# Feed-forward layers: output low halves on VectorE, GpSimd's subtractions moved within the step, the first block step one pair later, the last outputs column by column

### What is the reference?

```python
D_MODEL, SEQ, D_FF = 1024, 512, 2816
...
def swiglu_ffn(h, w1, w3, w2):
    return (jax.nn.silu(h @ w1) * (h @ w3)) @ w2
...
# first block: mixer, then feed-forward layer 0
x = x + gt2[:, None, :] * swiglu(modulate(rmsnorm(x, g_ffn[l]), sh2, sc2), w_ffn_in[l], w_ffn_out[l])
...
# second block: a mixer and a feed-forward layer, twice (feed-forward layers 1 and 2)
h = h + mix
h = h + swiglu_ffn(rmsnorm_2(h, norm_ffn_g[layer]), ffn_w1[layer], ffn_w3[layer], ffn_w2[layer])
...
return rmsnorm_2(h, final_g)
```

### What does the change do?

In each of the three feed-forward layers:

- The low halves of the output weights (`out_low`) are made by VectorE; GpSimd made them before.
- GpSimd's subtractions of a step stand at another place in its list. The two for the pair's own second blocks come after the wait for `form_kept`, ScalarE's copy of the step's fourth block product; then follow, after the pair's gate tile is done, the low half of a sum for the next step, and the low half of a first block for the step after the next.
- Pair (2, 0), the first block step, becomes a plain pair with four output tiles behind it (`last_plain`); block steps start with pair (2, 1), 17 in a layer for 18.
- The last outputs go column by column: `older` and `newer` alternate per output tile; before, four tiles took one operand each before the next operand was read. `dve_resid` adds one column ahead of the split (`lag`).
- In a step VectorE's joins, sums and output additions, and ScalarE's copies, change places. The DMA order of the weights follows.

The core of the diff (cut: index helpers, DMA order, the waits of `form` on TensorE, and renamed conditions):

```diff
@@ -42,8 +42,10 @@
 SCORE_BANKS_LAST = (0, 4, 1, 0, 4, 1, 0)
 ROUNDS = FC // 2
 FIRST_FORM = 2
-FORM_STEPS = 2 * (ROUNDS - FIRST_FORM)
+FORM_STEPS = 2 * (ROUNDS - FIRST_FORM) - 1
 OUT_ROUNDS = ROUNDS - FIRST_FORM
+OUT_HALVES = 2 * OUT_ROUNDS + 1
...
+def blocked(r, p):
+
+    return (r, p) > (FIRST_FORM, 0)
+
...
@@ -478,28 +521,24 @@
 
             q = Q_FFI[e]
...
-            def out_low(o, i):
-
-                pool.wait_ge(S["out_hi_done"], 2 * (OUT_ROUNDS * e + o) + i + 1)
-                pool.tensor_tensor(out_lo[i][:, :], out_raw[i][:, :], out_hi[i][:, :].bitcast(F32), ALU.subtract)\
-                    .then_inc(S["out_lo_done"], 1)
-
             pool_rounds(pool, q, q + FIRST_FORM)
-            first_form(FIRST_FORM, 0)
-            third_sum_low(FIRST_FORM, 0)
-            out_low(0, 0)
+            for s in (0, 1):
+                pool_lo(pool, s, q + FIRST_FORM)
+            first_low(FIRST_FORM, 1)
+            first_sum_low(FIRST_FORM, 1)
+            first_low(FIRST_FORM + 1, 0)
...
                 for p in range(2):
+                    if not blocked(r, p):
+                        continue
                     i = form_step(e, r, p)
-                    final = (r, p) == (ROUNDS - 1, 1)
-                    nr, np_ = (r, 1) if p == 0 else (r + 1, 0)
-                    if not final:
-                        first_form(nr, np_)
                     pool.wait_ge(S["form_sum"], 5 * i + 5)
+                    pool.wait_ge(S["form_kept"], 3 * i + 3)
                     pool.wait_ge(hi_done[2 * p], q + r + 1)
                     pool.tensor_tensor(f_lo[p][0], w_12[p], f_hi[p][0].bitcast(F32), ALU.subtract).then_inc(lo_done[2 * p], 1)
                     pool.wait_ge(hi_done[2 * p + 1], q + r + 1)
                     pool.tensor_tensor(f_lo[p][2], w_22[p], f_hi[p][2].bitcast(F32), ALU.subtract)\
                         .then_inc(lo_done[2 * p + 1], 1)
-                    if final:
-                        for s in range(4):
-                            pool_lo(pool, s, q + ROUNDS)
-                        continue
-                    third_sum_low(nr, np_)
-                    out_low(nr - FIRST_FORM, np_)
+                    if following(r, p)[0] < ROUNDS:
+                        pool.wait_ge(unit_done[2 * p], q + r + 1)
+                        first_sum_low(*following(r, p))
+                    if r + 1 < ROUNDS:
+                        first_low(r + 1, p)
+                    else:
+                        for s in (2 * p, 2 * p + 1):
...
+
+            def last_plain():
+
+                pe.wait_ge(S["ffn_val"], pair_no(e, FIRST_FORM - 1, 0) + 1)
+                for s in (0, 1):
+                    pe_unit(pe, s, s, Q_FFI[e] + FIRST_FORM, h_hi, h_lo)
+                for n in range(4):
+                    out(0, n)
...
@@ -1181,25 +1234,56 @@
             def last_outputs():
 
                 q = Q_FFI[e] + ROUNDS
-                for half in range(2):
+
+                def older(n):
+                    if n == 0:
+                        pe.wait_ge(S["ffn_lo"], pair_no(e, ROUNDS - 2, 1) + 1)
+                        pe.wait_ge(lo_done[0], q + 1)
+                    elif n == 4:
+                        pe.wait_ge(S["out_lo_done"], out_half(e, OUT_ROUNDS, 0) + 1)
+                    pe.wait_ge(S["out_add"], 8 * OUT_ROUNDS * (e + 1) - 3 + min(n, 3))
+                    hi, lo = (w_hi[0], w_lo[0]) if n < 4 else (out_hi[0], out_lo[0])
+                    mm = out_tiles(LAST_BANKS[n], n, ROUNDS - 2, hi, lo, True, False)
+                    if n == 3:
+                        mm.then_inc(unit_done[0], 1)
+
+                def newer(n):
+                    if n == 0:
+                        pe.wait_ge(S["ffn_lo"], pair_no(e, ROUNDS - 1, 1) + 1)
+                        pe.wait_ge(lo_done[1], q + 1)
+                    bank = LAST_BANKS[n]
+                    if n < 4:
+                        mm = out_tiles(bank, n, ROUNDS - 1, w_hi[1], w_lo[1], False, True)
+                        mm.then_inc(*((unit_done[1], 1) if n == 3 else (S["out_unit"], 1)))
+                        return
+                    w = slice(n % 4 * P, n % 4 * P + P)
                     for t in range(2):
-                        s, r = 2 * t + half, ROUNDS - 2 + t
-                        pe.wait_ge(lo_done[s], q + 1)
-                        pe.wait_ge(S["ffn_lo"], pair_no(e, r, 1) + 1)
-                        for n in range(4 * half, 4 * half + 4):
-                            if half == t == 0:
-                                pe.wait_ge(S["out_add"], 8 * OUT_ROUNDS * (e + 1) - 3 + n)
-                            mm = out_tiles(LAST_BANKS[n], n, r, w_hi[s], w_lo[s], t == 0, t == 1)
-                            if n % 4 == 3:
-                                mm.then_inc(unit_done[s], 1)
-                            elif t == 1:
-                                mm.then_inc(S["out_unit"], 1)
+                        g, s = gu_at(ROUNDS - 1, t), 2 + t
+                        if n == 4:
+                            pe.wait_ge(lo_done[s], q + 1)
+                        pe.matmul(ps[:, bank, :], w_lo[s][:, w], gu_hi[:, g, :], start=False, stop=False)
+                        pe.matmul(ps[:, bank, :], w_hi[s][:, w], gu_lo[:, g, :], start=False, stop=False)
+                        mm = pe.matmul(ps[:, bank, :], w_hi[s][:, w], gu_hi[:, g, :], start=False, stop=(t == 1))
+                        if n == 7:
+                            mm.then_inc(unit_done[s], 1)
+                        elif t == 1:
+                            mm.then_inc(S["out_unit"], 1)
+
+                older(0)
+                older(1)
...
             first()
             hidden(1, h_ready(pe, h_base + KC) if e == 0 else None)
+            last_plain()
             for r in range(FIRST_FORM, ROUNDS):
                 for p in range(2):
-                    form(r, p)
+                    if blocked(r, p):
+                        form(r, p)
...
@@ -1780,13 +1864,13 @@
 
                 act.wait_ge(raw_full[2 * p], 16 * (q + r) + 16)
                 act.wait_ge(unit_done[2 * p], q + r)
-                act.wait_ge(unit_done[2 * p + 1], q + r)
                 act.activation(f_hi[p][0], w_11[p], ACT.Copy).then_inc(S["form_high"], 1)
...
 
+            def last_plain():
+
+                first_form(FIRST_FORM, 1)
+                sums_1_3(FIRST_FORM, 1)
+                sum_2(FIRST_FORM, 1)
+                gate(0, FIRST_FORM)
+                first_form(FIRST_FORM + 1, 0)
+                gated(0, FIRST_FORM)
+                out_high(0, 1)
+
...
@@ -1846,34 +1932,37 @@
                 act.wait_ge(S["side_mm"], 2 + 4 * i + 2)
                 act.wait_ge(S["form_sum"], 5 * i + 5)
                 act.activation(f_hi[p][1], w_x[p][:, :], ACT.Copy).then_inc(S["form_kept"], 1)
+                if not final:
+                    sums_1_3(*after)
                 act.wait_ge(S["side_mm"], 2 + 4 * i + 3)
                 act.wait_ge(raw_full[2 * p + 1], 16 * (q + r) + 16)
                 act.activation(f_hi[p][2], w_22[p], ACT.Copy).then_inc(hi_done[2 * p + 1], 1)
                 if not final:
-                    sums_1_3(nr, np_)
+                    sum_2(*after)
                 act.wait_ge(S["side_mm"], 2 + 4 * i + 4)
                 wait_former(act, S["joined"], 5 * i)
                 act.activation(p_five[:, :], ps[:, C22, 0:HT], ACT.Copy).then_inc(S["form_kept"], 1)
-                if final:
-                    for s in (0, 1):
-                        act_hi(act, s, q + ROUNDS)
-                else:
-                    sum_2(nr, np_)
-                    out_high(nr - FIRST_FORM, np_)
+                out_high(after[0] - FIRST_FORM, after[1])
                 gate(p, r)
+                if r + 1 < ROUNDS:
+                    first_form(r + 1, p)
                 gated(p, r)
+                if r + 1 == ROUNDS:
+                    for s in (2 * p, 2 * p + 1):
+                        act_hi(act, s, q + ROUNDS, D if p == 0 else D // 2)
 
             if e:
+                terms(0)
                 act_rms(act, i)
             for r in range(FIRST_FORM):
                 hidden(r)
+            last_plain()
             for r in range(FIRST_FORM, ROUNDS):
                 for p in range(2):
-                    form(r, p)
-            for s in (2, 3):
-                act_hi(act, s, q + ROUNDS)
+                    if blocked(r, p):
+                        form(r, p)
             n = q + ROUNDS + 1
-            ahead = [[(0, n)], [], [], [], [(2, n), (1, n)], [], [], [], [(3, n)]]
+            ahead = [[], [], [], [], [(0, n), (1, n)], [], [], [], [(2, n), (3, n)]]
...
@@ -2346,12 +2435,16 @@
             return lambda n: (unit_done[n % 4], q0 + n // 4 + 1)
 
         def dve_resid(dve, i, done, bank, gate=None, source=None, h_base=None, gain=None,
-                      twice=False, parts=None, last=False):
+                      twice=False, parts=None, last=False, lag=0):
 
...
-            for n in range(KC):
```

(178 more changed lines are left out.)

40 lines of the change are left out of this document (16 added, 24 removed).

### What does the profiler show before the change?

How to read it: one execution, slowest core, us unless ns; L and a number is a source line. 1 busy time by engine, 2 the same in 40 slices (tenths; PEclk the granted TensorE clock), 3 DMA queues, 4 the chain that set the end, 5 groups by cost and what they waited for, 6 DMA issues and landing times.

```text
span 2180.6 us, 33691 instructions
## 1 busy us (share of the span) xinstructions
PE 2116.7 (97%) x12685; PEld 1817.0 (83%) x12685; DVE 1581.9 (73%) x2250; ACT 1013.7 (46%) x1685; POOL 982.2 (45%) x541
## 2 busy tenths in 40 slices
PE   8999999999997999998999999999999999999997
PEld 6888888888886999996777988887888887998886
DVE  3216555634479888867968999995788877999994
ACT  3415555733254444444564344344666754434433
POOL 3332233344344655543854556553333333655552
PEclk9999999999999999999999999999999999999999
DMA  7221222265622333332132323323222222332321
GB/s 304 78 68 49 78 77 78 70 239 173 227 92 73 112 96 108 97 98 92 30 107 68 116 87 98 106 78 97 78 78 77 68 68 78 101 103 88 102 93 58
DMA packets 59554, 217.31 MB, mean 100 GB/s; under 512 B 6624, under 2 KB 7776, under 8 KB 58272
## 3 DMA queue, kind: packets, MB, share of 16 engines
q1 hardware_dynamic: 59424, 215.54, 31.1%
HBM read 213.42 MB, written 2.10 MB: 99 GB/s over the span
## 4 chain that ended last, share of the span: by engine, by line
PE 60%; DVE 22%; issue 11%; ACT 6%; DMA 1%; SPq 0%; DVEq 0%; ACTq 0%
PE ps L665 11%; PE ps L666 10%; PE ps L667 10%; DVE x L2340 3%; PE ps L1111 3%; PE ps L1113 3%; PE ps L1112 3%; DVE w_raw L2491 3%; PE ps L1126 2%; PE ps L1127 2%; PE ps L1128 2%; DVE w_raw L2498 2%; DVE w_lo L2504 1%; DVE fval L2427 1%; ACT sa L1764 1%
## 5 line engine op out<-in xcount | busy, mean ns | idle before, releaser
L469 POOL TENSOR_TENSOR w_lo<-w_raw,w_hi 128x1024 fp32r<-128x1024 f32 x184 | 448.7, 2459 | 666.5 <-ACT w_hi L1450 665.6
L665 PE MATMUL ps<-h_hi,w_lo 128*128 128x512 f32 x960 | 391.7, 408 | 11.2 <-DVE h_lo L2334 9.7
L666 PE MATMUL ps<-h_lo,w_hi 128*128 128x512 f32 x960 | 376.7, 392 | 0.0
L667 PE MATMUL ps<-h_hi,w_hi 128*128 128x512 f32 x960 | 376.3, 392 | 0.0
L1450 ACT ACTIVATE w_hi<-w_raw 128x1024 fp32r<-128x1024 f32 x184 | 189.3, 1051 | 165.2 <-PE ps L667 84.8
L1111 PE MATMUL ps<-ht_hi,w_lo 128*128 128x256 f32 x864 | 245.7, 284 | 0.0
L1112 PE MATMUL ps<-ht_lo,w_hi 128*128 128x256 f32 x864 | 245.4, 284 | 0.0
L1113 PE MATMUL ps<-ht_hi,w_hi 128*128 128x256 f32 x864 | 245.3, 284 | 0.0
L665 PEld LDWEIGHTS ps<-h_hi,w_lo 128*128 128x128 f32 x960 | 181.6, 189 | 59.8 <-DVE h_lo L2334 11.7
L1111 PE MATMUL ps<-h_hi,w_lo 128*128 128x256 f32 x648 | 189.8, 293 | 30.3 <-DVE fval L2435 11.5
L667 PEld LDWEIGHTS ps<-h_hi,w_hi 128*128 128x128 f32 x960 | 181.6, 189 | 39.1
(11 more groups left out here) (467 smaller groups left out, 4944.9 us busy)
## 6 DMA issues: line engine op xcount, KB each, us to landing
w_raw<-in_w_ffn_in SPq DMA_DIRECT2D x132, 512.0 KB, 3.7
out_raw<-in_w_ffn_out SPq DMA_DIRECT2D x54, 512.0 KB, 5.9
w_raw<-in_w_hg SPq DMA_DIRECT2D x40, 512.0 KB, 4.0
w_raw<-in_w_conv_gate SPq DMA_DIRECT2D x32, 512.0 KB, 3.8
w_raw<-in_w_merge SPq DMA_DIRECT2D x32, 512.0 KB, 4.6
ada_w<-in_w_ada SPq DMA_DIRECT2D x32, 512.0 KB, 4.7
w_raw<-in_w_cp SPq DMA_DIRECT2D x20, 512.0 KB, 3.9
w_raw<-in_w_qkv SPq DMA_DIRECT2D x16, 512.0 KB, 3.9
```

The lines of the kernel that those rows point to most:

```text
L469: pool.tensor_tensor(w_lo[s][:, 0:n], raw[s][:, 0:n], w_hi[s][:, 0:n].bitcast(F32), ALU.subtract).then_inc(lo_done[s], 1)
L665: pe.matmul(out, wl, hi, start=first, stop=False)
L666: pe.matmul(out, wh, lo, start=False, stop=False)
L667: return pe.matmul(out, wh, hi, start=False, stop=last)
```

### What were the times without the change?

| | before |
|---|---|
| time, median of 3 runs (range) | 2181.15 us (2180.93 to 2182.8) |
| time of the profiled execution | 2182.3 us |
| its span | 2180.6 us |
| mean granted TensorE clock | 0.989 |
| busy, share of the span: PE | 2116.7 us, 97% |
| PEld (weight loads) | 1817.0 us, 83% |
| DVE (VectorE) | 1581.9 us, 73% |
| ACT (ScalarE) | 1013.7 us, 46% |
| POOL (GpSimd) | 982.2 us, 45% |
| chain that ended last | PE 60%, DVE 22%, issue 11%, ACT 6%, DMA 1% |

### Faster or slower?

New time over old: 0.9759, so faster.

| | before | after |
|---|---|---|
| time, median (range) | 2181.04 us (2179.81 to 2182.8), 4 runs | 2128.24 us (2127.01 to 2131.36), 4 runs |
| ratio to before, 95% interval | | 0.9759 [0.9743, 0.9776] |
| span of the profiled execution | 2180.6 us | 2127.1 us |
| mean granted clock | 0.989 | 0.995 |

A forecast was written before the change was run, and what follows sets the result against it. TensorE bounds the feed-forward layers, with VectorE holding it back a little in layers 1 and 2; 20 + 9 + 8 + 5 - 4 - 5 + 5 = 38 us faster gives 2143 us, range 2127 to 2161 us.

The forecast's parts named there:

- the start of layer 0: At layer 0's first step, the plain pair needs no sums and fills most of TensorE's gap: 9 us faster.
- the starts of layers 1 and 2: Before the first block steps of layers 1 and 2, the plain pair fills TensorE's gap: 8 us faster together.
- GpSimd's later place: GpSimd's second-block low halves, after a copy, come only just ahead of TensorE's need: 0.1 us in 51 steps, 5 us slower.
- the last outputs: Column by column outputs halve the 9.7 us of waits for the split: 5 us faster.
- VectorE's collisions with GpSimd in the block steps of layers 1 and 2: Moving GpSimd's output subtraction brings these layers near layer 0's pace: about 0.6 us in 34 steps, 20 us faster.
- 5 us for the clock: Clock regained after the shorter gaps: 5 us faster.
- The plain pair's price: A plain pair has 24,576 columns for 21,504: 1.4 us each, 4 us slower in three layers.
- strongest way to end slower: TensorE waits 1.5 us for GpSimd's late work in each of 51 steps: 77 us, about 2215 us; slower had chance 0.05.

### Why was the prediction right, and why the gain was larger?

The kernel before took 2181.04 us and the changed one 2128.24 us. The prediction was 2143 us, with a range of 2127 to 2161 us: the direction and the mechanism in the steps were right, the gain was 53 us for 38, and the time lies 1 us above the low end of the range. That it lies inside is in part luck: the start of layer 0 gave some 5 us less than forecast, while three other terms (the starts of layers 1 and 2, GpSimd's later place, the last outputs) gave more. With layer 0 as forecast the time would have been near 2123 us. The terms, one by one.

**The main cause: VectorE's collisions with GpSimd in the block steps of layers 1 and 2, 20 to 22 us (predicted 20).** The prediction was that GpSimd's output subtraction stretches VectorE's work, and that with it gone the steps would be 0.6 us shorter; its own rows showed 0.8 us. A step has matmuls for 15.56 us, but took 16.30 us, in 28 of the 34 steps. VectorE was busy 15.5 us of it, 4.9 us of that lost beside GpSimd: 2.90, 1.78, 1.45 and 1.45 us for four instructions that take 0.68 us when GpSimd isn't running. The one of 2.90 us, the fourth sum of weight blocks, stood ahead of the scaling of the gate, for which TensorE's weight loads waited 0.73 us at the start of the next step, 21.2 us in all. The end of a stretched instruction shows the mechanism: GpSimd's subtraction ran from 1348.81 to 1351.39 us, and VectorE's sum, started at 1349.03 us, ended at 1351.93 us, some 0.5 us behind it. VectorE stood until GpSimd was through. Instructions with one operand in PSUM (the `ps` tiles that TensorE writes; the others here lie in SBUF) weren't touched: an addition to `x` took 0.69 us while GpSimd subtracted. The Trainium skill (SBUF — State Buffer, Who interferes with whom) states this rule, that a VectorE instruction with two SBUF inputs contends with a GpSimd instruction that reads SBUF, that one with at most one SBUF input (outside the two-port modes) does not, and that the loser blocks fully; by these durations, the trace agrees.

The move of the output subtraction alone, in the kernel before, took 19.7 us off (2161.96 us), with all steps but a layer's first at 15.56 us. But the move was not needed for it. In the changed kernel with that subtraction back on GpSimd the steps stayed at 15.56 us (2131.57 us), and in the kernel before, two VectorE instructions exchanged, so that the gate is scaled ahead of the fourth sum, took 20.3 us off (2161.35 us). The prediction priced only the work moved, 1.3 us added to VectorE and 2.2 us of standing taken away. What it didn't see is that the collisions kept each other up: VectorE came late, so its next sums fell beside GpSimd's subtractions again. Layer 0 before, without the scaling, had the same 2.2 us collision on another instruction (2.89 us for 0.68), and still kept 15.56 us a step:

```profile
865.97 2.89 DVE L2506 TENSOR_TENSOR w_lo<-w_raw,w_hi 128x512 fp32r<-128x512 f32 x1
868.78 0.68 DVE L2508 TENSOR_TENSOR w_x<-w_raw 128x512 f32<-128x512 f32 x1
...
865.55 2.75 POOL L496 TENSOR_TENSOR out_lo<-out_raw,out_hi 128x1024 fp32r<-128x1024 f32 x1
```

Layer 2 before shows the drift. Its steps took 18.33, then 15.56 three times, then 16.17 and 16.30 us. In the second to the sixth of them VectorE began the stretched sum of 1.78 us 2.9, 3.1, 3.4, 4.3 and 4.4 us after TensorE's first matmul of the step: it fell behind while TensorE still kept its pace, and from 3.4 us on all four instructions were stretched. In layer 0's steady steps that sum began 1.5 us behind the first matmul and took 0.69 us. Either relief lets VectorE run ahead of the collisions: its work in a step fell from 15.5 to 12.8 us with the move and to 13.3 us with the exchange. That the two are each enough is shown; that lateness feeds the collisions is read from these durations and starts, and wasn't varied by itself.

**The starts of layers 1 and 2: the right place, but 11 us net for 5 (8, less 2.8 for the plain pairs).** The prediction had a wait ahead of each layer's first block step, filled by the plain pair. Before, TensorE stood 4.8 and 4.5 us there, 9.3 us for the 8 taken. The first block step itself took 16.9 and 18.3 us for 15.56, in layer 1 in part at 1.2 GHz (granted clock 0.89 from 1188 to 1204 us); the prediction had only a share of its 5 us for the clock for that. In layer 2, 1.3 of the 18.3 us belong to the collisions: with the two instructions exchanged it took 17.0 us. Now there is no gap there and the first step takes 15.56 us. Against the kernel before with the two instructions exchanged, which has the same pace in all later steps, the two layers are 5.6 and 5.3 us shorter.

**The start of layer 0: wrong, 3 us net for 8 (9, less 1.4 for the plain pair).** The step was that the plain pair needs no sums and so fills the gap. It needs no sums, but its low half comes from GpSimd behind a high half on ScalarE, and ScalarE has that in its list only behind the high halves of the input's sums (`ht_hi`), for which it waits for VectorE. VectorE, ScalarE and GpSimd at that place, after the change:

```profile
674.07 2.43 DVE L2574 TENSOR_TENSOR ht_lo<-h_sum,ht_hi 128x1024 fp32r<-128x1024 f32 x2
...
672.86 1.06 ACT L1859 ACTIVATE ht_hi<-h_sum 128x1024 fp32r<-128x1024 f32 x1 [4.77 <-DVE h_sum L2563]
...
675.63 1.99 ACT L1534 ACTIVATE w_hi<-w_raw 128x1024 fp32r<-128x1024 f32 x2
...
676.75 5.14 POOL L512 TENSOR_TENSOR w_lo<-w_raw,w_hi 128x1024 fp32r<-128x1024 f32 x2 [14.51 <-ACT w_hi L1534]
```

GpSimd stood 14.5 us for that high half. TensorE's gap went from 11.5 to 7.2 us only, and the plain pair behind it ran in part at 1.2 GHz (granted clock 0.76 over the 21 us from 671.6 to 692.6 us).

**The plain pair's price: 0.9 us for the 1.4 us assumed.** Its 48 matmuls start every 0.228 us, 10.9 us; the 84 of a block step start every 0.120 us, 10.1 us. Pricing by columns was too dear, since the small matmuls take more per column.

**GpSimd's later place: nothing, for 5 us.** The step was that GpSimd's second low halves, behind a copy of the fourth block product, come just too late for TensorE, 0.1 us in each of 51 steps. With GpSimd's wait for the copied product taken out of the changed kernel, the time was 2131.25 us, the steps 15.56 us as with it. In the changed kernel the first of these subtractions ends at 1320.75 us in a step where TensorE comes to its result at 1321.49 us: it fits, with 0.7 us to spare, and the steps' even pace shows no wait for it in any of them. The prediction's strongest way to end slower, TensorE waiting 1.5 us in each step for it, hung on this.

**The last outputs: the largest miss, 16 us for 5 (and a share of 5 for the clock).** The prediction halved a 9.7 us wait of TensorE for the split of the finished outputs behind layers 0 and 1. In fact almost all of it went, 9.7 to 0.5 us, and with it the stretch at half clock. Before, TensorE stood 4.4 and 1.8 us behind layer 0, and for some 10 us from the end of the first wait on, the second one included, it ran at 1.2 GHz, its matmuls 0.43 us apart for 0.23; after the change the granted clock is 1.00 there:

```profile
988.00:1010.00 22.00, 15.83 (x52) 11.78 (x51) 18.09 (x28) 9.08 (x14) 7.61 (x3) 0.77 0.31 101
```

```profile
984.00:1000.00 16.00, 15.46 (x65) 11.76 (x64) 14.55 (x26) 10.82 (x15) 5.07 (x3) 1.00 0.43 127
```

The first row is of before, 52 matmuls in 22 us; the second of after, 65 in 16 us. The Trainium skill (TensorE: Matmul & The Clock Gate, Part 1: The HAM clock gate) calls the slow clock the state after idling that activity releases; the fall behind the two waits, and no fall where they are gone, agree. A finished column comes every 2.7 us now, the 12 matmuls of both operands, where before four came 1.4 us apart and then none for a while. Before, VectorE took 3.4 us for a column, 0.8 us of it standing for ScalarE's high half of what it had just added:

```profile
981.13 0.75 DVE L2334 SCALAR_TENSOR_TENSOR h_lo<-x,gain_xg,h_hi 128x512 fp32r<-128x512 f32 x1 [0.79 <-ACT h_hi L1709]
```

With the addition one column ahead this wait is gone in all but one column, and a column takes 2.5 us where the next ones are ready. With only the old order of operands put back the kernel took 2138.97 us, 10.7 us more (9 us of it behind the layers), and with only VectorE's addition one column ahead taken out 2132.78 us. Behind layer 0 both count (5.9 and 4.0 us); behind layer 1 either is enough for the 3.8 us; at the end the order alone gives the 2.9 us.

Together: 22 us of steps (by the kernel with the two instructions exchanged), 11 us of the starts of layers 1 and 2, 3 us in layer 0, 16 us behind the layers, and 1 us from the stretch up to layer 0, which the change doesn't touch, make the 53.5 us between the two profiled spans.

### What carries over to other kernels?

Where VectorE and GpSimd share the preparation of operands, compare the mean duration of each VectorE group with its fastest one: the excess is standing time, and it lies where the two lists happen to meet, so exchanging two instructions can be worth as much as moving work. Before a change that fills a gap is credited, follow the filler's own operands back through every engine's list. A wait of TensorE costs more than its own length when the clock falls behind it (5.7 us of waits behind layer 0 were worth 9.5 us here), and an even pace of results to the engine that consumes them removes both.

### What did the runs show of the hardware that was not expected?

- One engine pair can hold a slower rhythm that no single collision explains: 16.30 us a step with four stretched instructions, 15.56 us with two (2.9 and 1.2 us) in layer 0, and with two or three in layers 1 and 2 once two instructions were exchanged, from the same work.
- Matmuls of 256 columns start every 0.120 us and those of 512 every 0.228 us at a granted clock of 1.00: 0.47 and 0.445 ns a column.
- The length of an untouched stretch (up to layer 0) varied from 627.7 to 632.6 us between the profiles. That is more than the 3.0, 3.3 and 4.5 us by which three of the altered kernels lie above the changed one, so such differences are read from the stretches and not from the whole times.
